# RWKV-7 layer on eight cores: N and Z of the triangular inverse side by side, both from one matmul of 128 columns

## The chip, the cores and the metric

The kernel runs on one Trainium2 chip, on all 8 of its cores, with no traffic between them. Each core takes one prompt sequence of 2,048 tokens and 16 of the 128 sample sequences of 4 tokens each. The metric is the device time of the slowest core in microseconds. A core has a matmul engine (TensorE, PE in the profile, with its weight loads as PEld), VectorE (DVE), ScalarE (ACT), GpSimd (POOL) and SyncE (SP), which starts transfers. Each engine works through its own list of instructions in order and waits on semaphores. Matmul results go to PSUM, 8 banks of 512 float32 per partition, and ACT or DVE carries them to SBUF.

## The reference

One layer computes a projection `h @ w_in`, a convolution branch, an RWKV-7 branch, their gated merge and a feed-forward part. The change lies in the RWKV-7 branch, whose recurrence over tokens is, per head with 64 x 64 state:

```python
def step(s, inp):
    r_t, w_t, k_t, v_t, kk_t, a_t = inp
    sk = jnp.einsum('bhvk,bhk->bhv', s, kk_t)
    s = (s * w_t[:, :, None, :]
         - sk[..., None] * (kk_t * a_t)[:, :, None, :]
         + v_t[..., None] * k_t[:, :, None, :])
    return s, jnp.einsum('bhvk,bhk->bhv', s, r_t)
```

The kernel does this in chunks of 64 tokens. Within a chunk the tokens depend on each other through a strictly triangular 64 x 64 matrix N per head, and the chunk needs the inverse of I - N, applied to its right-hand side. As N to the power 64 is zero, the inverse is a product of (I + N to the power 2^k), built up by squaring.

## The kernel before

**Passes and stages.** The prompt is cut into 4 passes of 512 tokens, each 8 chunks of 64. A pass runs, in this order: projections (`lora`, `decays`, `elem`), the WKV stage (`wkv`), in pass 0 the samples, group norm, gates, convolution, output projections and the feed-forward part. Every engine has a program of its own with the same sequence of steps.

**The inverse.** Two heads lie on the 128 partitions, eight such pairs (`KC`) along the columns, so that each 64-token product for all 16 heads is 16 matmuls of 64 x 64 by 64 columns, one per half of the partitions and pair, into one PSUM bank (512 columns); each matmul has its own weight load. AA holds the transposed power A (the side that is loaded as weights), NN the power N, ZZ the running sum Z. Level 0 makes `a2` (the next A) and `n2` (the next N). Levels 1 to 3 make `a2`, `n2` and `zz` (A times Z), level 4 `a2` and `zz`, level 5 `zz` alone. ACT copies `a2` into AA (L900) and `n2` into NN (L903); DVE adds `zz` to the former Z (L1230). Z of level 0, N plus the identity, is made on POOL (L1500). Products and their bank come from `product` (L495 is its matmul); chunk 8, the samples, has one level only.

**The order.** `wkv_order` lays three chunks over each other. In round t, here called a tick, it runs: level 0 of chunk t, level 3 of chunk t-1, RX of chunk t-2 (`state_x`, L519 and L521), level 1 of t, level 4 of t-1, the scores of t+1 (L464 and L466, five banks, masked by DVE at L1218 and L1221 in the order B0, B1, C, K0, K1), the tokens of t-1 (L479, transposes, copied by ACT), RU of t-2 (`state_u`, L530), level 2 of t, level 5 of t-1, and RY of t-2 (`state_y`, L542 to L552, then Hadd and Hb on DVE at L1235 and L1237). A full tick is 448 matmuls: 48 for the scores (32 of them with 128 columns), 48 transposes, 224 for the inverse, 32 for RX, 16 for RU and 80 for RY.

**Banks.** `bank` hands out the 8 PSUM banks in turn. Before PE writes into one, it waits for the event that its former user named, which is the copy or sum that reads it last. A tick takes 25 of them. Each wait is an instruction of its own on PE's list, left out if the same semaphore was already seen at that value.

Of the kernel before, what the change touches and what calls it, by code (L numbers as in the profile page):

```python
# [7 lines left out]
F32 = mybir.dt.float32  # L8
BF16 = mybir.dt.bfloat16
# [11 lines left out]
KC = 8  # L21
# [94 lines left out]
class Counts:  # L116
# [14 lines left out]
    def done(self, name, *key, by=1):  # L131
        s, base = self.sem(name), name.split(":")[0]
        self.total[base] += by
        self.marks[(name,) + key] = self.total[base]
        return s, by
# [4 lines left out]
    def on(self, name, *key):  # L140
        return self.sem(name), self.values.get((name,) + key, 1)
# [22 lines left out]
def emit(nc, values):  # L164
    C = Counts(nc, values)
    on, done = C.on, C.done
# [12 lines left out]
    es = ExitStack()  # L179
# [17 lines left out]
    Hst = sbt("H32", [128, KC, 64], F32)[:]  # L197
    Hb = sbt("Hb", [128, KC, 64], BF16)[:]
    SH = sbt("SH", [128, SHN], BF16)
    psb = [es.enter_context(nc.psum_tensor(f"ps{i}", [128, 512], F32)) for i in range(8)]  # L200

    def cs(name):
        o, n = _COFF[name]
        return cstb[:, o:o + n]

    identb = cs("ident")
    bones, bdiv, eqm, odv, rowm = cs("bones"), cs("bdiv"), cs("eq"), cs("odiv"), cs("rowm")
# [7 lines left out]
    def take(n, dt):  # L215
        n16 = n * (2 if dt == F32 else 1)
        o = arena[0]
        arena[0] += (n16 + 1) // 2 * 2
        assert arena[0] <= SHN, arena[0]
        v = SH[:, o:o + n16]  # L220
        return v.bitcast(F32) if dt == F32 else v

    t3 = lambda k, c, dt: take(k * c, dt).rearrange("p (k c) -> p k c", k=k)
# [20 lines left out]
    arena[0] = inner  # L244
    ych = t3(KC, 576, F32)
    t512 = lambda: take(512, BF16)
    LM, NM, ZZ, AA, NN, tok, X, U = {}, {}, {}, {}, {}, {}, {}, {}
    LM[0], NM[0] = t3(KC, 128, BF16), t3(KC, 128, BF16)
    ZZ[0], AA[2], NN[2] = [t512(), t512()], [t512(), t512()], [t512(), t512()]
    tok[0] = [t512(), t512(), t512()]  # L250
    X[0], U[0] = t512(), t512()
    rest = arena[0]
    for s in (1, 2, 3):
        LM[s], NM[s], ZZ[s] = t3(KC, 128, BF16), t3(KC, 128, BF16), [t512(), t512()]
    for s in (0, 1):
        AA[s], NN[s] = [t512(), t512()], [t512(), t512()]
    tok[1] = [t512(), t512(), t512()]
    X[1], U[1] = t512(), t512()

# [61 lines left out]
    h8 = lambda t: t.rearrange("p (h v) -> p h v", h=8)  # L321
    c64 = lambda ap: ap.rearrange("p (c q) -> p c q", q=64)
    s4 = lambda ap: ap.rearrange("p (s t) -> p s t", t=4)
    bc_mid = lambda ap, n: ap.unsqueeze(1).to_broadcast([ap.shape[0], n, ap.shape[1]])
# [19 lines left out]
    ALL, LO, HI = list(range(8)), [0, 1, 2, 3], [4, 5, 6, 7]  # L344
    SID = [LO, HI]
    half = lambda c: slice(c * 64, c * 64 + 64)
    HALVES = (half(0), half(1))
    KIND = (1, 0, 2)
    tcol = lambda ci: slice(ci * 64, ci * 64 + 64)
    nlev = lambda ci: 1 if ci == 8 else 5  # L350
    nin = lambda ci, lev: NM[ci % 4][:, :, 0:64] if lev == 0 else h8(NN[ci % 3][lev % 2])
    prev_chunk = lambda p, ci: (p, ci - 1) if ci else (p - 1, 7)

    def wkv_order(p):
# [25 lines left out]
    BANK = {}  # L380
# [6 lines left out]
    def pe_program():  # L387
        P, q = nc.tensor, Queue(nc.tensor)
        freed = {b: [] for b in ALL}
        turn = {id(ALL): 0, id(LO): 0, id(HI): 0}  # L390

        def bank(pool, key, *until):


            b = pool[turn[id(pool)] % len(pool)]
            turn[id(pool)] += 1
            for event in freed[b]:
                q.wait_ge(*on(*event))
            freed[b] = list(until)
            BANK[key] = b  # L400
            return b

        def hT_ready(p):
# [79 lines left out]
        def inverse(p, ci, lev):  # L483
            key, last = (p, ci, lev), nlev(ci)
            A_ = h8(AA[ci % 3][lev % 2])
            if lev == 0:
                q.wait_ge(*on("dve.sc", "C", p, ci))
            else:
                q.wait_ge(*on("act.AA", *key))

            def product(name, lhs, rhs, *until):
                k = bank(ALL, (name, *key), *until)
                for kc in range(KC):
                    for hs in HALVES:
                        m = P.matmul(psb[k][hs, kc * 64:(kc + 1) * 64], lhsT=lhs[hs, kc, :], rhs=rhs[hs, kc, :], start=True, stop=True)  # L495
                m.then_inc(*done("pe." + name, *key))

            if lev < last:
                if lev > 0:
                    q.wait_ge(*on("act.NN", *key))  # L500
                product("a2", nin(ci, lev), A_, ("act.AA", p, ci, lev + 1))
                if lev < last - 1:
                    product("n2", A_, nin(ci, lev), ("act.NN", p, ci, lev + 1))
            if lev >= 1:
                if lev == 1:
                    q.wait_ge(*on("pool.Z0", p, ci))
                else:
                    q.wait_ge(*on("dve.ZZ", p, ci, lev - 1))
                product("zz", A_, h8(ZZ[ci % 4][(lev - 1) % 2]), ("dve.ZZ", *key))

        def state_x(p, ci):

# [11 lines left out]
        def state_u(p, ci):  # L524
            pu = bank(ALL, ("pu", p, ci), ("act.U", p, ci))
            q.wait_ge(*on("act.X", p, ci))
            q.wait_ge(*on("dve.ZZ", p, ci, nlev(ci)))
            for kc in range(KC):
                for hs in HALVES:
                    m = P.matmul(psb[pu][hs, kc * 64:(kc + 1) * 64], lhsT=h8(ZZ[ci % 4][1])[hs, kc, :], rhs=h8(X[ci % 2])[hs, kc, :], start=True, stop=True)  # L530
            m.then_inc(*done("pe.pu", p, ci))

        def state_y(p, ci):
# [43 lines left out]
        def samples():  # L577
# [6 lines left out]
            for kc in range(KC + 1):  # L584
                if kc < KC:
                    k = bank(six, ("s0T", kc), ("act.H0T", kc))
                    q.wait_ge(*on("pool.Snb", kc))
                    for j in range(16):
                        for hs in HALVES:
                            m = P.transpose(out=bfv(k)[hs, j * 64:(j + 1) * 64], in_=Snb[kc % 2][hs, j, :], identity=identb[hs, hs])  # L590
                    m.then_inc(*done("pe.s0T", kc))
                if kc > 0:
                    c = kc - 1
# [4 lines left out]
                    for j in range(16):  # L598
                        for hs in HALVES:
                            m = P.matmul(psb[xy[c // 4]][hs, o:o + 128].rearrange("p (x t) -> p x t", x=2)[:, :, 4 * j:4 * j + 4], lhsT=H0T[c % 2][hs, j, :],  # L600
                                         rhs=QR[hs, c, 8, :].rearrange("p (x t) -> p x t", x=2)[:, :, 4 * j:4 * j + 4], start=False, stop=(j == 15 and c % 4 == 3))
                    m.then_inc(*done("pe.xy", c))
            k = bank(six, ("sXT",), ("act.X", 0, 8))
            q.wait_ge(*on("act.sXT", 1))
            for kc in range(KC):
                for hs in HALVES:
                    m = P.transpose(out=bfv(k)[hs, kc * 64:(kc + 1) * 64], in_=XT[hs, kc, :], identity=identb[hs, hs])
            m.then_inc(*done("pe.sXt"))
            pu = bank(six, ("pu", 0, 8), ("act.U", 0, 8))
            q.wait_ge(*on("act.X", 0, 8))  # L610
            q.wait_ge(*on("dve.ZZ", 0, 8, 1))
            for kc in range(KC):
                for hs in HALVES:
                    m = P.matmul(psb[pu][hs, kc * 64:(kc + 1) * 64], lhsT=h8(ZZ[0][1])[hs, kc, :], rhs=h8(X[1])[hs, kc, :], start=True, stop=True)
            m.then_inc(*done("pe.pu", 0, 8))
            q.wait_ge(*on("act.U", 0, 8))
            k = bank(six, ("sy",), ("dve.sy",))
            for kc in range(KC):
                for hs in HALVES:
                    m = P.matmul(psb[k][hs, kc * 64:(kc + 1) * 64], lhsT=U_[hs, kc, :], rhs=NM[0][hs, kc, 64:128], start=True, stop=True)  # L620
            m.then_inc(*done("pe.sy"))
            for kc in range(KC):
                q.wait_ge(*on("dve.hm", kc))
                q.wait_ge(*on("pool.H0W", kc))
                for g in range(2):
                    k = bank(six, ("sS", kc, g), ("act.So", kc, g))
# [6 lines left out]
                    for hs in HALVES:  # L633
                        m = P.matmul(psb[k][hs, :], lhsT=U_[hs, kc, :], rhs=Bhm[hs, g * 8:g * 8 + 8, :], start=False, stop=True)
# [182 lines left out]
    def act_program():  # L817
        A, q = nc.scalar, Queue(nc.scalar)
# [76 lines left out]
            A.copy(out=V_, in_=bfv(BANK[("tokV", p, ci)])[:, 0:512]).then_inc(*done("act.tok", "V", p, ci))  # L895

        def inverse(p, ci, lev):
            if lev < nlev(ci):
                q.wait_ge(*on("pe.a2", p, ci, lev))
                A.copy(out=AA[ci % 3][(lev + 1) % 2], in_=psb[BANK[("a2", p, ci, lev)]][:]).then_inc(*done("act.AA", p, ci, lev + 1))  # L900
            if lev < nlev(ci) - 1:
                q.wait_ge(*on("pe.n2", p, ci, lev))
                A.copy(out=NN[ci % 3][(lev + 1) % 2], in_=psb[BANK[("n2", p, ci, lev)]][:]).then_inc(*done("act.NN", p, ci, lev + 1))  # L903

        def wkv(p):
            for step, ci, lev in wkv_order(p):
# [219 lines left out]
    def dve_program():  # L1126
        V, q = nc.vector, Queue(nc.vector)
# [94 lines left out]

        def inverse(p, ci, lev):
            if lev >= 1:
                q.wait_ge(*on("pe.zz", p, ci, lev))
                if lev == 1:
                    q.wait_ge(*on("pool.Z0", p, ci))
                else:
                    q.wait_ge(*on("dve.ZZ", p, ci, lev - 1))
                V.tensor_tensor(out=ZZ[ci % 4][lev % 2], in0=psb[BANK[("zz", p, ci, lev)]][:], in1=ZZ[ci % 4][(lev - 1) % 2], op=ALU.add).then_inc(*done("dve.ZZ", p, ci, lev))  # L1230

        def state(p, ci):
            q.wait_ge(*on("pe.ph", p, ci))
# [211 lines left out]
    def pool_program():  # L1445
        G, q = nc.gpsimd, Queue(nc.gpsimd)
# [49 lines left out]
        def wkv(p):  # L1496
            for step, ci, lev in wkv_order(p):
                if step == "S":
                    q.wait_ge(*on("dve.sc", "B1", p, ci))
                    G.tensor_tensor(out=h8(ZZ[ci % 4][0]), in0=NM[ci % 4][:, :, 0:64], in1=bc_mid(eqm, 8), op=ALU.add).then_inc(*done("pool.Z0", p, ci))  # L1500
                elif step == "RY":
                    q.wait_ge(*on("dve.Hb", p, ci))
                    G.tensor_tensor(out=Hst, in0=Hst, in1=bc_last(WC[:, :, ci], 64), op=ALU.mult).then_inc(*done("pool.H", p, ci))
# [269 lines left out]
```

## Time and profile before

| what | us |
|---|---|
| median of the 2 runs shown | 2493.29 (2467.1 to 2519.49) |
| the profiled execution, its time | 2406.98 |
| its span, first to last instruction, slowest core (6) | 2405.9 |
| spans of the 8 cores | 2385.0 to 2405.9 |
| granted TensorE clock, mean of a core | 0.860 to 0.868 |
| busy in the span: PE, DVE, ACT, POOL | 1761.6, 1132.3, 947.2, 481.4 |
| the four WKV stages together | 504.5 |

The page of the profile gives the share of busy time of each engine over the span, the chain of work that ended last, the costliest groups of instructions by line, and the transfers. A group says how long its instructions were busy, the mean of one, and how long the engine stood idle just before them, with the one that ended the wait. "issue" stands for idle time in which the engine waited for nothing that the profile shows. Matmuls overlap, so the mean of one is longer than the time from one to the next.

### The profile page before, as it was taken

The numbers are of one execution on the slowest core, as the hardware profiler recorded it, in microseconds if no ns is written. First come the engines' busy times: TensorE is split into PE (matmuls) and PEld (weight loads), VectorE is DVE, ScalarE is ACT, GpSimd is POOL, SyncE is SP. The second block draws the span as 40 slices with busy tenths as digits, with TensorE's granted clock in tenths as the row PEclk, the third lists the DMA queues.
The fourth block names the chain that finished last, engine by engine and source line by source line (L and its number), as shares of the span: only waits on it lengthen the run. The fifth ranks groups of instructions, "written<-read, shape, count | busy, mean of one in ns | idle before, by whom it ended". The sixth has DMA issues, their size and how long they took to land.

```text
span 2405.9 us, 57159 instructions; the slowest of 8 cores (2385.0 to 2405.9 us)
## 1 busy us (share of the span) xinstructions
PE 1761.6 (73%) x22936; PEld 972.8 (40%) x22936; DVE 1132.3 (47%) x1743; ACT 947.2 (39%) x1922; POOL 481.4 (20%) x515
## 2 busy tenths in 40 slices
PE   2746655986898656598698656598598757598598
PEld 1326642543443246343243246343244236343243
DVE  2785426153422965525332965515342875425331
ACT  3635524332424445423333535423342535533231
POOL 2231141113111311113211321112211321111310
PEclk9878855998899878699799969699799978799799
DMA  8232033954988430093799530094599630184598
GB/s 146 36 45 38 4 89 83 152 123 70 166 130 156 53 55 5 3 166 63 118 164 179 72 54 5 2 143 86 89 171 158 83 54 5 42 127 83 79 144 140
DMA packets 235632, 215.60 MB, mean 90 GB/s; under 512 B 39472, under 2 KB 225968, under 8 KB 235343
## 3 DMA queue, kind: packets, MB, share of 16 engines
q0 software_dynamic: 179760, 154.61, 45.9%
q1 hardware_dynamic: 55615, 57.35, 8.6%
q8 instruction: 188, 3.08, 0.5%
q14 instruction: 69, 0.57, 0.1%
HBM read 341.87 MB, written 15.27 MB: 148 GB/s over the span
## 4 chain that ended last, share of the span: by engine, by line
PE 54%; DVE 15%; issue 13%; ACT 8%; DMA 8%; POOL 1%; DVEq 0%; SPq 0%; ACTq 0%; POOLq 0%
PE ps L416 13%; PE ps L786 10%; PE ps L762 9%; PE ps L495 5%; PE ps L719 4%; DMA wball<-w_in 3%; PE ps L466 2%; DMA wball<-w_out 2%; PE ps L745 1%; PE ps L479 1%; DVE SH L1173 1%; ACT SH L826 1%; DVE SH L1392 1%; DVE SH L1133 1%; DVE SH L1187 1%
## 5 line engine op out<-in xcount | busy, mean ns | idle before, releaser
L416 PE MATMUL ps<-hT,wball 128*128 128x512 bf16 (+2 forms) x2320 | 455.2, 357 | 44.2 <-DMA wball<-w_in 23.7
L416 PEld LDWEIGHTS ps<-hT,wball 128*128 128x128 bf16 x2320 | 203.2, 101 | 289.4 <-issue 94.0
L762 PE MATMUL ps<-SH,wball 128*128 128x512 bf16 (+1 forms) x1280 | 238.2, 349 | 7.5 <-ACT SH L1065 5.6
L786 PE MATMUL ps<-wball,SH 128*128 128x512 bf16 (+1 forms) x1088 | 237.2, 379 | 0.0
L495 PE MATMUL ps<-SH 64*64 64x64 bf16 x7200 | 164.7, 204 | 87.9 <-issue 78.9
L495 PEld LDWEIGHTS ps<-SH 64*64 64x64 bf16 x7200 | 150.7, 120 | 96.1 <-issue 94.7
L1230 DVE TENSOR_TENSOR SH<-ps,SH 128x512 bf16<-128x512 f32 x161 | 107.7, 689 | 173.4 <-PE ps L495 172.2
L762 PEld LDWEIGHTS ps<-SH,wball 128*128 128x128 bf16 x1280 | 109.3, 99 | 132.3 <-issue 18.0
L786 PEld LDWEIGHTS ps<-wball,SH 128*128 128x128 bf16 (+1 forms) x1088 | 105.9, 98 | 130.3 <-issue 6.3
L1400 DVE TENSOR_TENSOR SH<-ps,SH 128x512 bf16<-128x512 f32 (+1 forms) x160 | 91.9, 595 | 133.1 <-ACT SH L1078 132.9
L416 PE MATMUL ps<-SH,wball 128*128 128x512 bf16 (+1 forms) x640 | 123.1, 355 | 23.8 <-ACT SH L1047 23.2
L1078 ACT ACTIVATE SH<-ps 128x512 f32<-128x512 f32 (+1 forms) x160 | 80.1, 521 | 141.9 <-PE ps L762 139.4
L900 ACT CAST SH<-ps 128x512 bf16<-128x512 f32 x161 | 96.3, 599 | 95.5 <-PE ps L495 95.1
L719 PE MATMUL ps<-SH 128*64 128x512 bf16 x1024 | 116.1, 379 | 2.4 <-ACT SH L1030 1.2
L1473 POOL DMA_DIRECT2D wball<-w_in x84 | 74.6, 895 | 215.2 <-PE ps L416 156.5
L1415 DVE TENSOR_TENSOR SH<-ps,gain 128x512 f32<-128x512 f32 (+1 forms) x34 | 23.4, 688 | 199.7 <-ACT SH L1099 199.7
L440 PE MATMUL ps<-SH,cstb_sb 128*128 128x512 bf16 x80 | 29.9, 403 | 107.1 <-ACT SH L868 56.4
L745 PE MATMUL ps<-wball,merged 128*128 128x512 bf16 (+1 forms) x272 | 74.3, 435 | 45.6 <-DMA wball<-w_out 42.6
L1099 ACT ACTIVATE SH<-ps 128x512 f32<-128x512 f32 (+1 forms) x34 | 20.3, 597 | 204.5 <-PE ps L786 204.5
L416 PEld LDWEIGHTS ps<-SH,wball 128*128 128x128 bf16 x640 | 55.4, 100 | 90.7 <-issue 35.4
L826 ACT ACTIVATE SH<-ps,pneg 128x512 f32<-128x512 f32 (+1 forms) x130 | 77.5, 615 | 30.5 <-PE ps L416 19.9
L1132 DVE SCALAR_TENSOR_TENSOR SH<-plast,pcolt,SH 128x1 bf16<-128x1 f32 (+1 forms) x104 | 49.7, 477 | 82.9 <-ACT plast L828 82.5
(222 smaller groups left out, 3124.5 us busy)
## 6 DMA issues: line engine op xcount, KB each, us to landing
wball<-w_in POOLq DMA_DIRECT2D x32, 1024.0 KB, 12.5
wball<-w_up POOLq DMA_DIRECT2D x32, 1024.0 KB, 13.6
wball<-w_dn POOLq DMA_DIRECT2D x32, 1024.0 KB, 9.8
wball<-w_in POOLq DMA_DIRECT2D x52, 512.0 KB, 10.8
xs<-x_p SPq DMA_DIRECT2D x24, 512.0 KB, 10.5
SH<-SH SPq DMA_DIRECT2D x64, 135.5 KB, 3.4
gain<-gains SPq DMA_DIRECT2D x16, 512.0 KB, 8.8
wball<-w_ro POOLq DMA_DIRECT2D x8, 1024.0 KB, 10.5
```

The costliest lines, as they stand in the source:

```text
L416: m = P.matmul(psb[bs[si]][:, 0:c1 - c0], lhsT=w[:, k, oc * 128:(oc + 1) * 128], rhs=rhs[:, k, c0:c1], start=(k == 0), stop=(k == nk - 1))
L495: m = P.matmul(psb[k][hs, kc * 64:(kc + 1) * 64], lhsT=lhs[hs, kc, :], rhs=rhs[hs, kc, :], start=True, stop=True)
L719: m = P.matmul(psb[k][cq * 64:cq * 64 + 64, 0:512], lhsT=Dt[kc % 2][:, g * 2 + cq, :], rhs=U4[kc // 2 % 2][:, kc % 2, cq, 2 * g:2 * g + 51 ...
L745: m = P.matmul(psb[k][0:r, :], lhsT=merged[:, kc, b * 128:b * 128 + r], rhs=wt("wout", p, hf)[:, kc, :], start=(kc == 0), stop=(kc == KC - 1))
L762: m = P.matmul(psb[k][:, 0:c1 - c0], lhsT=w[:, kc, oc * 128:(oc + 1) * 128], rhs=h2T[:, kc, c0:c1], start=(kc == 0), stop=(kc == KC - 1))
L786: m = P.matmul(psb[ks[b]][0:r, :], lhsT=aT[:, fg * 8 + f, b * 128:b * 128 + r], rhs=w[:, f, :], start=(fg == 0 and f == 0), stop=(fg == 3 ...
L826: m = A.activation(out=dst[:, c0:c1], in_=pv[:, 0:c1 - c0], func=AF.Identity, scale=omu(rc))
L900: A.copy(out=AA[ci % 3][(lev + 1) % 2], in_=psb[BANK[("a2", p, ci, lev)]][:]).then_inc(*done("act.AA", p, ci, lev + 1))
L1078: A.activation(out=rtmp[oc % 2][:, c0:c1], in_=psb[BANK[("up", p, i, oc, si)]][:, 0:c1 - c0], func=AF.Relu).then_inc(*done("act.relu", p, ...
L1230: V.tensor_tensor(out=ZZ[ci % 4][lev % 2], in0=psb[BANK[("zz", p, ci, lev)]][:], in1=ZZ[ci % 4][(lev - 1) % 2], op=ALU.add).then_inc(*done ...
L1400: V.tensor_tensor(out=aT[:, i * 4 + oc, c0:c1], in0=psb[BANK[("up", p, i, oc, si)]][:, 0:c1 - c0], in1=rtmp[oc % 2][:, c0:c1], op=ALU.mult ...
L1473: G.dma_start(out=dst, in_=source[stage](i)).then_inc(*done(f"dma.w{h % 6}", stage, p, i, by=16))
```

## The change

N and Z of one chunk now lie side by side in one tile NZ, 8 blocks of 128 columns: 64 of N, 64 of Z. There are two such tiles for each of four chunks, in turns by level. At levels 1 to 3 (`joint`) one product `nz` of 16 matmuls with 128 columns multiplies A with both, into two neighbouring PSUM banks, and takes the place of `n2` and `zz`. It waits for A, N and Z together, and it is issued ahead of `a2`, which was first before. ACT copies N out of every 128 columns of the two banks, then A. DVE adds Z from the other 64 columns; it waits for ACT's copy, as both read the same banks. `pair` takes two banks from the ring, from an even one on, and leaves one out if it must. PSUM is declared as one tensor for that. Levels 0, 4 and 5 keep their products.

```diff
-    psb = [es.enter_context(nc.psum_tensor(f"ps{i}", [128, 512], F32)) for i in range(8)]
+    psall = es.enter_context(nc.psum_tensor("psall", [128, 4096], F32))
+    psb = [psall[:, i * 512:(i + 1) * 512] for i in range(8)]
...
+    zof = lambda ci, lev: NZ[ci % 4][(lev + 1) % 2][:, :, 64:128]
+    joint = lambda ci, lev: 1 <= lev < nlev(ci) - 1
+    two = lambda b: psall[:, b * 512:(b + 2) * 512].rearrange("p (k c) -> p k c", c=128)
...
+        def pair(key, *until):
+            turn[id(ALL)] += turn[id(ALL)] % 2
+            b = bank(ALL, key, *until)
+            bank(ALL, (*key, "upper"), *until)
+            return b
...
-                product("a2", nin(ci, lev), A_, ("act.AA", p, ci, lev + 1))
-                if lev < last - 1:
+                if not joint(ci, lev):
+                    product("a2", nin(ci, lev), A_, ("act.AA", p, ci, lev + 1))
+                if lev == 0 and last > 1:
                     product("n2", A_, nin(ci, lev), ("act.NN", p, ci, lev + 1))
...
-                product("zz", A_, h8(ZZ[ci % 4][(lev - 1) % 2]), ("dve.ZZ", *key))
+                if joint(ci, lev):
+                    k = pair(("nz", *key), ("dve.ZZ", *key))
+                    both = two(k)
+                    for kc in range(KC):
+                        for hs in HALVES:
+                            m = P.matmul(both[hs, kc, :], lhsT=A_[hs, kc, :], rhs=NZ[ci % 4][lev % 2][hs, kc, :], start=True, stop=True)
+                    m.then_inc(*done("pe.nz", *key))
+                    product("a2", nin(ci, lev), A_, ("act.AA", p, ci, lev + 1))
+                else:
+                    product("zz", A_, zof(ci, lev - 1), ("dve.ZZ", *key))
...
+            if joint(ci, lev):
+                q.wait_ge(*on("pe.nz", p, ci, lev))
+                A.copy(out=nin(ci, lev + 1), in_=two(BANK[("nz", p, ci, lev)])[:, :, 0:64]).then_inc(*done("act.NN", p, ci, lev + 1))
...
-                q.wait_ge(*on("pe.zz", p, ci, lev))
+                if joint(ci, lev):
+                    q.wait_ge(*on("act.NN", p, ci, lev + 1))
+                    zz = two(BANK[("nz", p, ci, lev)])[:, :, 64:128]
+                else:
+                    q.wait_ge(*on("pe.zz", p, ci, lev))
+                    zz = h8(psb[BANK[("zz", p, ci, lev)]][:])
...
-                V.tensor_tensor(out=ZZ[ci % 4][lev % 2], in0=psb[BANK[("zz", p, ci, lev)]][:], in1=ZZ[ci % 4][(lev - 1) % 2], op=ALU.add).then_inc(*done("dve.ZZ", p, ci, lev))
+                V.tensor_tensor(out=zof(ci, lev), in0=zz, in1=zof(ci, lev - 1), op=ALU.add).then_inc(*done("dve.ZZ", p, ci, lev))
```

## Rows read from the trace of the kernel before

**Rows 1.** The page: its head, and busy time with share and instructions.
```profile
span 2405.9 us, 57159 instructions; the slowest of 8 cores (2385.0 to 2405.9 us)
...
PE 1761.6 (73%) x22936; PEld 972.8 (40%) x22936; DVE 1132.3 (47%) x1743; ACT 947.2 (39%) x1922; POOL 481.4 (20%) x515
```

**Rows 2.** Busy time by engine in the four WKV stages, columns in the first line.
```profile
core 6: us, PE busy (x) PEld busy (x) DVE busy (x) ACT busy (x) POOL busy (x), PEclk, DMA share, GB/s
173.10:302.70 129.60, 85.66 (x3712) 81.41 (x3712) 64.77 (x102) 64.73 (x124) 17.75 (x16) 0.83 0.19 28
856.00:980.50 124.50, 83.69 (x3584) 78.96 (x3584) 61.07 (x96) 63.24 (x120) 16.59 (x15) 0.82 0.18 29
1405.30:1531.20 125.90, 84.08 (x3584) 79.39 (x3584) 61.47 (x96) 63.18 (x120) 16.59 (x15) 0.80 0.19 29
1954.30:2078.80 124.50, 82.45 (x3584) 77.51 (x3584) 61.27 (x96) 63.04 (x120) 16.59 (x15) 0.84 0.20 29
```

**Rows 3.** Waits in the second WKV stage: us in total, times, longest.
```profile
DVE SH L1230 <- PE ps L495: 44.6, 25, 3.4
PEld ps L495 <- issue: 27.5, 18, 4.0
```

**Rows 4.** Timeline at the lower clock: start, us, engine, line, what, count, [idle before].
```profile
927.96 0.49 PE L495 MATMUL ps<-SH 64*64 64x64 bf16 x12 [1.75 <-issue]
...
929.23 1.28 DVE L1221 TENSOR_TENSOR SH<-ps,cstb_sb 128x512 bf16<-128x512 f32 x2
...
929.61 1.07 PE L466 MATMUL ps<-SH,gbuf 64*64 64x128 bf16 x16
930.45 0.67 PE L479 MATMUL ps<-cstb_sb,gbuf 64*64 64x64 bf16 x16
930.89 0.64 PE L479 MATMUL ps<-cstb_sb,merged 64*64 64x64 bf16 x16
```

**Rows 5.** Chain of work that ended last, first stage: start, us, what.
```profile
253.16 1.40 issue
256.88 1.42 issue
260.59 1.76 issue
```

**Rows 6.** The page, DMA queues of instructions: packets, MB, share of 16 engines.
```profile
q8 instruction: 188, 3.08, 0.5%
q14 instruction: 69, 0.57, 0.1%
```

**Rows 7.** The same in the second WKV stage alone (856.0 to 980.5).
```profile
q8 instruction: 29, 0.48, 1.5%
```

**Rows 8.** Timeline of PE at full clock, scores and tokens.
```profile
943.74 0.49 PE L466 MATMUL ps<-SH,gbuf 64*64 64x128 bf16 x11 [1.03 <-issue]
944.04 0.44 PE L479 MATMUL ps<-cstb_sb,gbuf 64*64 64x64 bf16 x16
944.29 0.44 PE L479 MATMUL ps<-cstb_sb,merged 64*64 64x64 bf16 x16
```

**Rows 9.** Timeline at the end of the second stage, where single chains show.
```profile
973.96 0.69 DVE L1237 TENSOR_TENSOR Hb<-H,SH 128x512 bf16<-128x512 f32 x1
974.80 0.26 PE L519 MATMUL ps<-SH 64*64 64x64 bf16 x2 [1.81 <-DVE Hb L1237]
...
975.59 0.27 PE L521 MATMUL ps<-Hb,SH 64*64 64x64 bf16 x2
975.96 0.59 ACT L913 CAST SH<-ps 128x512 bf16<-128x512 f32 x1 [3.14 <-PE ps L521]
```

**Rows 10.** Costliest groups: busy, mean ns | idle before, and its releaser.
```profile
L1230 DVE TENSOR_TENSOR SH<-ps,SH 128x512 bf16<-128x512 f32 x161 | 107.7, 689 | 173.4 <-PE ps L495 172.2 <-DVE SH L1230 0.8
L900 ACT CAST SH<-ps 128x512 bf16<-128x512 f32 x161 | 96.3, 599 | 95.5 <-PE ps L495 95.1
L1221 DVE TENSOR_TENSOR SH<-ps,cstb_sb 128x512 bf16<-128x512 f32 x132 | 84.9, 682 | 5.6 <-PE ps L466 5.0
```

More of the change, by code:

```diff
@@ L246, in emit @@
     t512 = lambda: take(512, BF16)
-    LM, NM, ZZ, AA, NN, tok, X, U = {}, {}, {}, {}, {}, {}, {}, {}
+    LM, NM, NZ, AA, tok, X, U = {}, {}, {}, {}, {}, {}, {}
     LM[0], NM[0] = t3(KC, 128, BF16), t3(KC, 128, BF16)
-    ZZ[0], AA[2], NN[2] = [t512(), t512()], [t512(), t512()], [t512(), t512()]
+    NZ[0], AA[2] = [t3(KC, 128, BF16), t3(KC, 128, BF16)], [t512(), t512()]
     tok[0] = [t512(), t512(), t512()]
@@ L253, in emit @@
     for s in (1, 2, 3):
-        LM[s], NM[s], ZZ[s] = t3(KC, 128, BF16), t3(KC, 128, BF16), [t512(), t512()]
+        LM[s], NM[s], NZ[s] = t3(KC, 128, BF16), t3(KC, 128, BF16), [t3(KC, 128, BF16), t3(KC, 128, BF16)]
     for s in (0, 1):
-        AA[s], NN[s] = [t512(), t512()], [t512(), t512()]
+        AA[s] = [t512(), t512()]
     tok[1] = [t512(), t512(), t512()]
@@ L350, in emit @@
     nlev = lambda ci: 1 if ci == 8 else 5
-    nin = lambda ci, lev: NM[ci % 4][:, :, 0:64] if lev == 0 else h8(NN[ci % 3][lev % 2])
+    nin = lambda ci, lev: NM[ci % 4][:, :, 0:64] if lev == 0 else NZ[ci % 4][lev % 2][:, :, 0:64]
+    zof = lambda ci, lev: NZ[ci % 4][(lev + 1) % 2][:, :, 64:128]
+    joint = lambda ci, lev: 1 <= lev < nlev(ci) - 1
+    two = lambda b: psall[:, b * 512:(b + 2) * 512].rearrange("p (k c) -> p k c", c=128)
     prev_chunk = lambda p, ci: (p, ci - 1) if ci else (p - 1, 7)
@@ L529, in state_u @@
                 for hs in HALVES:
-                    m = P.matmul(psb[pu][hs, kc * 64:(kc + 1) * 64], lhsT=h8(ZZ[ci % 4][1])[hs, kc, :], rhs=h8(X[ci % 2])[hs, kc, :], start=True, stop=True)
+                    m = P.matmul(psb[pu][hs, kc * 64:(kc + 1) * 64], lhsT=zof(ci, nlev(ci))[hs, kc, :], rhs=h8(X[ci % 2])[hs, kc, :], start=True, stop=True)
             m.then_inc(*done("pe.pu", p, ci))
@@ L613, in samples @@
                 for hs in HALVES:
-                    m = P.matmul(psb[pu][hs, kc * 64:(kc + 1) * 64], lhsT=h8(ZZ[0][1])[hs, kc, :], rhs=h8(X[1])[hs, kc, :], start=True, stop=True)
+                    m = P.matmul(psb[pu][hs, kc * 64:(kc + 1) * 64], lhsT=zof(8, 1)[hs, kc, :], rhs=h8(X[1])[hs, kc, :], start=True, stop=True)
             m.then_inc(*done("pe.pu", 0, 8))
@@ L900, in inverse @@
                 A.copy(out=AA[ci % 3][(lev + 1) % 2], in_=psb[BANK[("a2", p, ci, lev)]][:]).then_inc(*done("act.AA", p, ci, lev + 1))
-            if lev < nlev(ci) - 1:
+            if lev < nlev(ci) - 1 and not joint(ci, lev):
                 q.wait_ge(*on("pe.n2", p, ci, lev))
-                A.copy(out=NN[ci % 3][(lev + 1) % 2], in_=psb[BANK[("n2", p, ci, lev)]][:]).then_inc(*done("act.NN", p, ci, lev + 1))
+                A.copy(out=nin(ci, lev + 1), in_=h8(psb[BANK[("n2", p, ci, lev)]][:])).then_inc(*done("act.NN", p, ci, lev + 1))
         def wkv(p):
@@ L1499, in wkv @@
                     q.wait_ge(*on("dve.sc", "B1", p, ci))
-                    G.tensor_tensor(out=h8(ZZ[ci % 4][0]), in0=NM[ci % 4][:, :, 0:64], in1=bc_mid(eqm, 8), op=ALU.add).then_inc(*done("pool.Z0", p, ci))
+                    G.tensor_tensor(out=zof(ci, 0), in0=NM[ci % 4][:, :, 0:64], in1=bc_mid(eqm, 8), op=ALU.add).then_inc(*done("pool.Z0", p, ci))
                 elif step == "RY":
```

## Prediction

> **What bounds the kernel now.** I read the page first: over the whole span PE is the busiest engine, with 22,936 matmuls and as many weight loads [rows 1]. That says little here, because the change touches one stage only. So I took the busy time of each engine in the four stretches from the first score product to the last state product of a pass, one WKV stage per pass. They last 129.6, 124.5, 125.9 and 124.5 us, 504.5 us together, and in the second PE is busy for 83.7 us, VectorE (DVE) for 61.1 and ScalarE (ACT) for 63.2 [rows 2]. No engine fills the stage, so something makes PE wait. The view of waits in the second stage names it: PE's weight loads at L495 stood idle 18 times, 27.5 us in all, with the releaser "issue", which means that nothing the profile shows released them [rows 3]. DVE at L1230, the Z sums, in turn waited 44.6 us for those products: PE is late, not DVE.
>
> The timeline shows what these stops are. At 927.96, after a stop of 1.75 us, PE goes on with a run of 12 matmuls at L495 [rows 4]. A product there is 16 matmuls, so the stop fell inside one, where there is no semaphore to wait for. On the chain of waits three such stops end at 254.56, 258.28 and 262.35 us: 3.7 and 4.1 us apart, 3.9 on average [rows 5]. A fixed beat without a semaphore points to the supply of instructions. The page counts 188 packets, 3.08 MB, on an instruction queue: 16.4 KB each. All instructions together, 57,159 in 3.08 + 0.57 MB, come to 64 bytes each, so a packet holds 256, or about 125 pairs of load and matmul with their waits [rows 1, 6]. PE's 45,872 loads and matmuls over 188 packets are 244, so this queue is PE's. In the second stage it moved 29 packets [rows 7]; that stage has 3,584 pairs [rows 2], 7,168 instructions, 28 packets. 124.5 us over 29 packets is 4.3 us each, with the start and the tail of the stage in it. I conclude that in mid-stage PE gets 256 instructions every 3.9 us and does them in less. **The stage is bound by the number of PE's instructions.**
>
> **The change part by part.** *Instructions removed.* At levels 1 to 3 the products n2 and zz, 32 matmuls and 32 loads, become nz, 16 and 16 of 128 columns. 8 chunks x 3 levels x 4 passes = 96 places, each 32 instructions fewer: 3,072, or 12.0 packets, 3 in each pass. At 3.9 us each: **-46.8 us**. Waits on PE stay about 26 in a tick (one round of the chunk pipeline), as I count them with the new banks.
>
> *PE time.* In full clock 16 matmuls of 64 columns follow each other in 0.25 us (944.04 to 944.29) and 11 of 128 columns in 0.30, 0.44 for 16 [rows 8]; at the lower clock 0.44 (930.45 to 930.89) and 0.84 [rows 4]. So two products in one save 0.06 or 0.04 us, 5.8 us over 96 at most. It is hidden while supply binds, so I don't add it.
>
> *The longer chain.* Before, DVE adds to Z straight from zz. Now the add waits for ACT's copy of N out of the same banks. From a level's first matmul to Z ready: before 0.75 (three products) + 0.3 (last matmul to the copying engine, 975.59 to 975.96 [rows 9]) + 0.69 [rows 10] + 0.15 (974.65 to 974.80 [rows 9]) = 1.9 us; after 0.44 + 0.3 + 0.60 (L900 [rows 10]) + 0.1 + 0.69 + 0.15 = 2.3. A2 now comes behind nz, and its copy behind N's; both are ready before Z. Queued behind the waiting add on DVE are the sum of level 4 and the five masks of the next chunk.
>
> *Banks.* A pair starts at an even bank, so a tick takes 26 places in the ring of eight instead of 25. By my count nz of level 2 then waits for the mask of C, its a2 for K0, and level 5's zz for K1; before, these were B0 for a2, C for zz and K0. That is one mask later, 0.64 us (two take 1.28 at 929.23 [rows 4]).
>
> *Does supply still bind?* A tick has 448 pairs and 26 waits, 922 instructions, 3.60 packets, 14.1 us; after, 826, 3.23 packets, 12.6 us. PE's own work at full clock: before 416 x 0.0156 + 32 x 0.0275 = 7.4 us, after 320 x 0.0156 + 80 x 0.0275 = 7.2. Waits without any supply gap: some 1.1 us for the masks (five of 0.64 = 3.2, against 2 us of PE work in scores, tokens and U) and 0.6 for Hb, so 9.1; after, 0.4 for the later Z and 0.64 for the later mask come on top: about 10. Both lie under 12.6, so the longer chain is **hidden in the supply gaps** and costs nothing; without that cover it would cost 1 us x 32 ticks = 32 us. At the lower clock it is different: PE's work is 416 x 0.0275 + 32 x 0.0525 = 13.1 before and 13.0 after, over 12.6: PE itself binds, with part of the waits. The granted clock of the stages is 0.80 to 0.84 [rows 2]; of two levels, 1.2 and 2.4 GHz, 0.82 means some 36% of the time at the lower. I take a loss of 0.7 us a tick there (0.4 for the work alone, 1.0 with waits) and 0.1 elsewhere, as waits fall unevenly on packets: 0.32 us x 32 = 10.1 us. The last chunk's level 3 stands in the tail of each pass, where chains bind: 4 x 0.4 = 1.6.
>
> *Strided copies.* ACT and DVE now read 64 of every 128 columns over two banks. No row shows that shape. The nearest, L1221, reads PSUM by blocks with a repeated mask in 0.68 us against 0.69 for the flat L1230 [rows 10]: I take nothing; if each of 192 took 0.1 us more, it would lie under the same cover. Z0 on POOL only writes elsewhere.
>
> Sum: -46.8 + 10.1 + 1.6 = **-35 us**. Ends: no loss, -47; 1.5 us lost a tick at the lower clock and 0.5 elsewhere (0.86 x 32 = 27.5, with the tail 29), -18.
>
> **A rule that speaks against it.** The stops come at a fixed beat inside products [rows 4, 5], so I hold the supply for the bound. The Trainium skill (Runtime: NRT & Kernel Launch, section Instruction fetch mechanics) agrees on refills of 16 KiB, 256 instructions, and the trace's 16.4 KB bears that out; but it calls the cost of crossing such a boundary "mostly hidden", which would leave the change with the first rival's saving below. The trace does not bear that out in these stages.
>
> **Rivals.** (1) The stops are not per instruction, and only PE's work shrinks: at most -5.8 us. For it: the number of packets alone proves no cause. Against it: the beat and the stops inside products. Chance 0.12. (2) The other side: Z behind N's copy becomes the beat of the stage. If PE stands still at each of the 96 places until Z is ready, 2.3 - 0.7 = 1.6 us, a tick gets 3 x 1.6 = 4.8 us; with 10 us of its own it would still end near 15, and slower by 2% (48 us, 1.5 us a tick) begins at 15.6 us. At the lower clock, 13.0 + 4.8 = 17.8 us, so with that clock for the whole stage: +3.7 x 32 = +118 us. Against it: between a joint level of a chunk and its next one PE has 1.2 to 2.6 us of other products (64 to 144 matmuls). Chance 0.05. (3) Supply saves the full 12 packets and denser work raises the granted clock: with packets at 4.06 us apart (the wider spacing above), -49 us, 2.0%. Chance 0.13. The forecast has the remaining 0.70.
>
> **How the numbers follow.** 2406.98 - 35 = 2372 us for a run like the profiled one, 0.9855 of it. The two runs shown have a median of 2493.29, 3.6% over the profiled execution, which itself is 2.4% under the faster of them; the ratio carried to that median gives 2457 us. The forecast's own range, -18 to -47, is there 2445 to 2475. As runs of one kernel lie that far apart, the range takes in a run at the profiled level with the full saving, 2358, and at the upper end rival 1 at the median, 2488. Faster by over 2% (about what a measurement of this kernel can tell from no change): 0.13 from rival 3. Within 2%: 0.70 + 0.12 = 0.82. Slower: 0.05.
>
> **What would show it.** In the profile after: 176 instruction packets instead of 188 and 3 fewer in each WKV stage; each stage 8 to 12 us shorter; stops of "issue" still there, some 3.9 us apart, but shorter; busy time of ACT and DVE unchanged. If the stages keep their length while 12 packets are gone, supply was not the bound (rival 1). If waits of PE at the joint step on DVE or ACT take the place of "issue", rival 2 holds. I would be wrong most easily in the loss at the lower clock.

## The result and the profile after

The kernel with the change takes 2360.86 us, median of eleven runs; the kernel before, on the same chip, 2404.37 us, median of ten. The ratio is **0.9818 [0.979, 0.9845]**, some 44 us less. Seven of these ten lie between 2401.68 and 2412.15 us, near the profiled execution before (2406.98); the two that gave the 2493.29 us are among the other three, which were disturbed, and the ratio goes by undisturbed runs alone.

The page of the kernel after, its head, busy times and the queues of instructions (packets, MB, share of 16 engines):
```profile
span 2360.7 us, 54068 instructions; the slowest of 8 cores (2338.4 to 2360.7 us)
...
PE 1754.3 (74%) x21400; PEld 951.3 (40%) x21400; DVE 1133.8 (48%) x1743; ACT 949.9 (40%) x1922; POOL 481.2 (20%) x515
...
q8 instruction: 176, 2.88, 0.5%
q14 instruction: 69, 0.57, 0.1%
```
Against [rows 1, 6], 1,536 matmuls and as many loads are gone, and twelve packets of q8, 188 to 176. DVE's and ACT's busy times stand where they stood; PE's fell by only 7 us. The span fell by 45.

Busy time by engine in the four WKV stages after, columns in the first line:
```profile
core 7: us, PE busy (x) PEld busy (x) DVE busy (x) ACT busy (x) POOL busy (x), PEclk, DMA share, GB/s
172.00:289.40 117.40, 81.91 (x3328) 76.59 (x3328) 65.13 (x102) 65.34 (x124) 17.72 (x16) 0.88 0.21 31
848.00:960.50 112.50, 77.50 (x3200) 72.11 (x3200) 61.00 (x95) 63.37 (x120) 16.59 (x15) 0.88 0.20 32
1392.70:1504.10 111.40, 76.88 (x3200) 71.37 (x3200) 60.90 (x95) 63.16 (x120) 16.58 (x15) 0.90 0.18 31
1927.40:2037.40 110.00, 77.99 (x3200) 72.62 (x3200) 60.89 (x95) 63.24 (x120) 16.59 (x15) 0.87 0.18 31
```
Together 451.3 us against 504.5 in [rows 2]. The slowest core is another one there, and cores differ by some us, so I also took the four stages on each of the eight cores, from the same first and last products: 499.0 us on average before, 453.3 after. These 45.7 us account for the whole gain: the mean span of the eight cores fell by 44.9 (2395.3 to 2350.4). The granted clock in the stages, 0.80 to 0.84 before, is now 0.87 to 0.90.

Waits in the second stage (us in total, times, longest), and q8 in the same stretch:
```profile
DVE SH L1259 <- ACT SH L921: 33.0, 21, 3.9
...
PEld psall L506 <- issue: 12.9, 12, 2.7
PE psall L506 <- issue: 9.7, 8, 2.6
...
PEld psall L526 <- issue: 4.8, 10, 1.2
```
```profile
q8 instruction: 26, 0.43, 1.5%
```
L495 of before is now L506 (`product`) and L526 (the joint product `nz`). The loads' stops of "issue" at these lines fell from 27.5 us [rows 3] to 12.9 + 4.8, and the stage has 26 packets for 29 [rows 7]. DVE's Z sum (now L1259) waits for ACT's copy of N (L921) where it waited for PE: the longer chain is there. Over all lines and the four stages, on the six cores whose matmul records are complete, PE's own stops of "issue" fell from 125.8 to 74.2 us a core, its waits for ACT and DVE rose from 43.6 to 64.2, and its busy time fell from 330.5 to 313.9.

The chain of work that ended last, in the second stage (start, us, what):
```profile
923.30 1.24 issue
...
927.25 1.27 issue
...
931.15 1.38 issue
```
These stops end at 924.54, 928.52 and 932.53 us, 3.98 and 4.01 apart. The beat is that of [rows 5]; a stage just has fewer of them.

The trace also shows at which instruction the stops stand. I numbered PE's loads, matmuls and waits in the order of its list. On the same six cores, 550 of PE's 551 stops of "issue" in the four stages before, and 418 of 468 after, come at number 184 to 191 of every 256, whatever product is there. Those of over 0.4 us end 1.3 to 1.5 us (four in five of them; median 1.4) after a packet of q8 has landed. So in these stages PE stops about once per packet, and goes on a fixed time after one has landed.

Costliest groups after (busy, mean ns of one, then idle before and its releaser):
```profile
L1259 DVE TENSOR_TENSOR SH<-psall,SH 128x512 bf16<-128x512 f32 x161 | 107.0, 689 | 146.8 <-ACT SH L921 134.0 <-PE psall L506 12.3 <-DVE SH L1259 0.4
...
L924 ACT CAST SH<-psall 128x512 bf16<-128x512 f32 x161 | 93.9, 606 | 63.8 <-PE psall L506 63.7
...
L921 ACT CAST SH<-psall 128x512 bf16<-128x512 f32 x96 | 57.9, 603 | 34.4 <-PE psall L526 33.9
```
The sums of Z, 96 of the 161 now strided, take 689 ns on average as before; the copy of N, always strided, takes 603, and the flat copies of [rows 10] took 599. Reading 64 of every 128 columns over two banks costs nothing here.

### The profile page after: what moved, and what is told of

Its sections match the earlier page's. It is cut to its first block, busy times and chain, and to the rows that moved or that the text cites. A ratio compares the mean times of both kernels' runs of the same rounds, so it can differ in the third digit from the quotient of the medians.

```text
span 2360.7 us, 54068 instructions; the slowest of 8 cores (2338.4 to 2360.7 us)
## 1 busy us (share of the span) xinstructions
PE 1754.3 (74%) x21400; PEld 951.3 (40%) x21400; DVE 1133.8 (48%) x1743; ACT 949.9 (40%) x1922; POOL 481.2 (20%) x515
## 3 DMA queue, kind: packets, MB, share of 16 engines
q0 software_dynamic: 179760, 154.61, 46.8%
## 4 chain that ended last, share of the span: by engine, by line
PE 53%; DVE 16%; issue 11%; ACT 10%; DMA 7%; POOL 1%; DVEq 0%; SPq 0%; ACTq 0%; POOLq 0%
PE psall L427 15%; PE psall L807 10%; PE psall L783 9%; PE psall L740 4%; DMA wball<-w_in 2%; PE psall L477 2%; PE psall L526 2%; PE psall L506 2%; DMA wball<-w_out 2%; PE psall L766 1%; DMA wball<-w_up 1%; ACT SH L847 1%; DVE SH L1197 1%; DVE SH L1421 1%; PE psall L490 1%
## 5 line engine op out<-in xcount | busy, mean ns | idle before, releaser
L427 PE MATMUL psall<-hT,wball 128*128 128x512 bf16 (+2 forms) x2320 | 468.4, 364 | 28.2 <-DVE SH L1184 9.4
L427 PEld LDWEIGHTS psall<-hT,wball 128*128 128x128 bf16 x2320 | 207.2, 103 | 282.1 <-issue 93.0
L783 PE MATMUL psall<-SH,wball 128*128 128x512 bf16 (+1 forms) x1280 | 237.4, 348 | 10.5 <-ACT SH L1089 5.4
L807 PE MATMUL psall<-wball,SH 128*128 128x512 bf16 (+1 forms) x1088 | 237.2, 379 | 0.0
L1259 DVE TENSOR_TENSOR SH<-psall,SH 128x512 bf16<-128x512 f32 x161 | 107.0, 689 | 146.8 <-ACT SH L921 134.0
L783 PEld LDWEIGHTS psall<-SH,wball 128*128 128x128 bf16 x1280 | 108.9, 99 | 135.1 <-issue 20.3
L807 PEld LDWEIGHTS psall<-wball,SH 128*128 128x128 bf16 (+1 forms) x1088 | 105.9, 99 | 130.3 <-issue 6.3
L427 PE MATMUL psall<-SH,wball 128*128 128x512 bf16 (+1 forms) x640 | 123.7, 357 | 23.9 <-ACT SH L1071 23.3
L1102 ACT ACTIVATE SH<-psall 128x512 f32<-128x512 f32 (+1 forms) x160 | 80.3, 522 | 143.6 <-PE psall L783 142.6
L506 PE MATMUL psall<-SH 64*64 64x64 bf16 x4128 | 104.9, 199 | 33.0 <-issue 26.9
L740 PE MATMUL psall<-SH 128*64 128x512 bf16 x1024 | 116.1, 379 | 3.2 <-DMA SH<-SH 1.9
L451 PE MATMUL psall<-SH,cstb_sb 128*128 128x512 bf16 x80 | 29.5, 399 | 116.1 <-ACT SH L889 66.4
L506 PEld LDWEIGHTS psall<-SH 64*64 64x64 bf16 x4128 | 92.5, 116 | 38.8 <-issue 37.5
L1123 ACT ACTIVATE SH<-psall 128x512 f32<-128x512 f32 (+1 forms) x34 | 20.3, 598 | 204.4 <-PE psall L807 204.4
L427 PEld LDWEIGHTS psall<-SH,wball 128*128 128x128 bf16 x640 | 55.6, 101 | 91.1 <-issue 36.2
```

Of the source, the lines that this page charges most:

```text
L427: m = P.matmul(psb[bs[si]][:, 0:c1 - c0], lhsT=w[:, k, oc * 128:(oc + 1) * 128], rhs=rhs[:, k, c0:c1], start=(k == 0), stop=(k == nk - 1))
L740: m = P.matmul(psb[k][cq * 64:cq * 64 + 64, 0:512], lhsT=Dt[kc % 2][:, g * 2 + cq, :], rhs=U4[kc // 2 % 2][:, kc % 2, cq, 2 * g:2 * g + 51 ...
L783: m = P.matmul(psb[k][:, 0:c1 - c0], lhsT=w[:, kc, oc * 128:(oc + 1) * 128], rhs=h2T[:, kc, c0:c1], start=(kc == 0), stop=(kc == KC - 1))
L807: m = P.matmul(psb[ks[b]][0:r, :], lhsT=aT[:, fg * 8 + f, b * 128:b * 128 + r], rhs=w[:, f, :], start=(fg == 0 and f == 0), stop=(fg == 3 ...
L1102: A.activation(out=rtmp[oc % 2][:, c0:c1], in_=psb[BANK[("up", p, i, oc, si)]][:, 0:c1 - c0], func=AF.Relu).then_inc(*done("act.relu", p, ...
L1259: V.tensor_tensor(out=zof(ci, lev), in0=zz, in1=zof(ci, lev - 1), op=ALU.add).then_inc(*done("dve.ZZ", p, ci, lev))
```

## The experiments

Two theories explain a gain of this size: fewer instructions to supply (the forecast), or less work on PE and another order of waits (rivals 1 and 2). Ratios are against the kernel before.

**The same columns in twice the instructions.** Banks, waits and order of the change are kept; only `nz` is again two matmuls of 64 columns with a load each.

```diff
-                        for hs in HALVES:
-                            m = P.matmul(both[hs, kc, :], lhsT=A_[hs, kc, :], rhs=NZ[ci % 4][lev % 2][hs, kc, :], start=True, stop=True)
+                        for part in (slice(0, 64), slice(64, 128)):
+                            for hs in HALVES:
+                                m = P.matmul(both[hs, kc, part], lhsT=A_[hs, kc, :], rhs=NZ[ci % 4][lev % 2][hs, kc, part], start=True, stop=True)
```


> The changed kernel with nz issued as two matmuls of 64 columns, N and Z apart, each with its own weight load; banks, waits, copies and order stay. Supply theory (PE gets 256 instructions every 3.9 us in the WKV stages): 3,072 instructions are back, 188 packets again, the four stages together back from some 453 to 499 us, time that of the kernel before, ratio 1.00. Rival, only PE's column time was saved: at most 96 x 0.06 = 5.8 us over the changed kernel, ratio 0.984.

Measured: **0.9977 [0.9956, 0.9999]**. The page and the four stages of this kernel:
```profile
q8 instruction: 188, 3.08, 0.5%
```
```profile
172.70:300.20 127.50, 84.87 (x3712) 79.30 (x3712) 65.24 (x103) 65.86 (x124) 17.75 (x16) 0.86 0.19 29
860.20:986.60 126.40, 83.17 (x3584) 77.97 (x3584) 61.16 (x96) 63.26 (x120) 16.59 (x15) 0.82 0.18 29
1411.00:1537.70 126.70, 86.08 (x3584) 80.99 (x3584) 61.03 (x95) 63.05 (x120) 16.59 (x15) 0.80 0.16 27
1961.20:2081.40 120.20, 80.57 (x3584) 75.67 (x3584) 61.21 (x96) 63.59 (x120) 16.59 (x15) 0.87 0.17 29
```
Twelve packets are back, the stages average 497.0 us over the cores (499.0 before), and nearly all of the gain is gone. In the second stage the loads' stops at the inverse's two lines come to 29.5 us, near the 27.5 of before the change:
```profile
PEld psall L527 <- issue: 18.6, 16, 2.5
...
PEld psall L506 <- issue: 10.9, 9, 3.0
```
The granted clock is back too, at 0.80 to 0.87. Layout, banks and the later sum, which this run keeps, bring next to no gain by themselves.

**The chain alone.** The kernel before, with the change's waits and order at levels 1 to 3: the products wait for A, N and Z first, `a2` comes last, ACT copies N ahead of A, and DVE's sum waits for that copy.

```diff
             if lev < last:
                 if lev > 0:
                     q.wait_ge(*on("act.NN", *key))
-                product("a2", nin(ci, lev), A_, ("act.AA", p, ci, lev + 1))
+                if late:
+                    q.wait_ge(*(on("pool.Z0", p, ci) if lev == 1 else on("dve.ZZ", p, ci, lev - 1)))
+                else:
+                    product("a2", nin(ci, lev), A_, ("act.AA", p, ci, lev + 1))
...
+            if late:
+                product("a2", nin(ci, lev), A_, ("act.AA", p, ci, lev + 1))
...
```


> The kernel before with the waits and the order of the change at levels 1 to 3, and nothing else of it: n2 and zz ahead of a2 and behind a wait for A, N and Z together, ACT copies N ahead of A, DVE's sum waits for ACT's copy of N. The list of PE stays as long as before. Supply theory: the longer chain lies in the supply gaps, ratio 1.000, within 0.4%. Rival, the chain sets the beat: about 1 us a tick, 32 us, ratio 1.013.

Measured: **0.9987 [0.9961, 1.0014]**, stages 497.4 us. With the old number of instructions the longer chain is hidden: PE waits 5.6 us more for ACT and DVE (43.6 to 49.2 a core over the four stages), and its stops of "issue" are shorter by more than that (125.8 to 112.7).

**The chain longer still.** The change, with DVE's sum waiting for the copy of A, which ACT makes behind N's: Z is 0.48 us later at 96 places, 46 us if nothing hid it.

```diff
-                    q.wait_ge(*on("act.NN", p, ci, lev + 1))
+                    q.wait_ge(*on("act.AA", p, ci, lev + 1))
```


> The changed kernel with DVE's sum at levels 1 to 3 waiting for ACT's copy of A as well, which comes 0.48 us behind that of N: Z is later at 96 places. Supply theory with cover to spare: no change, ratio 0.982. The forecast's loss at the lower clock: a third of 96 x 0.48 us, 15 us, ratio 0.988. Rival, the chain is the bound already: 46 us, ratio 1.00.

Measured: **0.9837 [0.9799, 0.9875]**; the intervals of the two ratios overlap, but the stages lengthened from 453.3 to 464.3 us on average. A quarter of the 46 us shows. PE's waits grew by 16.0 us a core and its stops of "issue" shrank by 14.1; the lower clock level, 22% of the stages in the change, has 27% here. So after the change the supply gaps still cover most of such a delay, and no longer all of it.

**Instructions of another kind.** The change, with a wait that has long been met ahead of each of the 32 matmuls of `nz` and `a2` at the 96 places: 3,072 instructions that do nothing.

```diff
...
+                            P.wait_ge(*on("act.AA", *key))
                             m = P.matmul(both[hs, kc, :], lhsT=A_[hs, kc, :], rhs=NZ[ci % 4][lev % 2][hs, kc, :], start=True, stop=True)
```


> The changed kernel with a wait on a semaphore value long reached ahead of each of the 32 matmuls of nz and a2 at 96 places: 3,072 instructions without any work, inside the WKV stages. Supply theory: 12 more packets, 188 again, +47 us over the changed kernel, ratio 1.00. Rival, matmuls and loads themselves were what cost: ratio 0.982 to 0.985.

Measured: **1.0979 [1.0941, 1.1016]**, 2649.22 us: a miss for both theories. The timeline of PE, the sixteen matmuls of one `nz`, first in this kernel and then in the change:
```profile
1010.23 2.22 PE L529 MATMUL psall<-SH 64*64 64x128 bf16 x16
```
```profile
920.85 0.63 PE L526 MATMUL psall<-SH 64*64 64x128 bf16 x16
```
Sixteen waits add 1.59 us, 99 ns each, with a granted clock of 1.00 in both stretches. Over the whole kernel it is 288 us for 3,072, 94 ns each, in which are also the twelve packets (188 again) and a lower granted clock (some 0.80 for 0.87). At 3.9 us for 256 an instruction's place in a packet is 15 ns; a wait costs far more than that, so this run says nothing on supply.

**The same number, in another stage.** The change, with 1,536 matmuls of 512 columns in the up and gate products cut into two of 256, each with its load: 3,072 instructions more where a matmul is long.

```diff
...
-                    for kc in range(KC):
-                        m = P.matmul(psb[k][:, 0:c1 - c0], lhsT=w[:, kc, oc * 128:(oc + 1) * 128], rhs=h2T[:, kc, c0:c1], start=(kc == 0), stop=(kc == KC - 1))
+                    for h0 in range(c0, c1, 256):
+                        h1 = min(h0 + 256, c1)
+                        for kc in range(KC):
+                            m = P.matmul(psb[k][:, h0 - c0:h1 - c0], lhsT=w[:, kc, oc * 128:(oc + 1) * 128], rhs=h2T[:, kc, h0:h1], start=(kc == 0), stop=(kc == KC - 1))
```


> The changed kernel with 1,536 matmuls of 512 columns outside the WKV stages (all of the up projection and of both merge gates) cut into two of 256, each with its own load: as many instructions more as the split of nz put back, 188 packets, but where a packet lasts 25 us and more. Supply theory: the place decides, so at most a few us over the changed kernel, ratio 0.982 to 0.987. Rival, an instruction costs its price wherever it stands: +46 us, ratio 1.00.

Measured: **0.9887 [0.9847, 0.9927]**, with 188 packets again, and a profiled span of 2362.3 us against 2360.7 (mean of the eight cores 2351.0 against 2350.4). The WKV stages stay at 452.9 us. By the two ratios 17 us come back (0.9887 - 0.9818 of 2404), with the extra matmuls' own time in them, against 38 in the first experiment: more than the few us expected, though the interval reaches down to 0.9847, and the profiled executions show hardly any. Which of the two is nearer stays open; both are well under 38. Where an instruction stands decides what its supply costs: it shows in the stage of small matmuls.

**One level instead of three.** `nz` at level 2 alone, four packets fewer than before.

```diff
-    joint = lambda ci, lev: 1 <= lev < nlev(ci) - 1
+    joint = lambda ci, lev: nlev(ci) > 1 and lev == 2
...
```


> The changed kernel with the joint product at level 2 only; levels 1 and 3 make n2 and zz apart as before. 1,024 instructions fewer than before, 4 packets, 184. Supply theory: a third of the gain, 4 x 3.9 = 15.6 us, ratio 0.9935. Rival, the gain lies in a bank or wait that only the full change moves: 1.000 or 0.982.

Measured: **0.9963 [0.9938, 0.9989]**, 9 us, less than the 15.6 that I expected; 0.9935 lies just outside. The profiled execution has a span of 2390.1 us, 15.8 under that of before, and its stages are 17.9 us shorter on average. The stages follow the packets; why the timed runs give less is open.

**Waits carried by the matmul.** What the wait instructions cost led to this: the change, with the last pending wait of PE put on the matmul behind it. PE has 741 wait instructions instead of 2,325, in the WKV stages 357 instead of 828.

```diff
+class Held(Queue):
...
+    def wait_ge(self, sem, value):
+        if self.passed.get(sem.name, 0) < value:
+            self.passed[sem.name] = value
+            self.held = [h for h in self.held if h[0].name != sem.name] + [(sem, value)]
+
+    def start(self, op, args, kw):
+        held, self.held = self.held, []
+        for h in held[:-1]:
+            self.engine.wait_ge(*h)
+        m = op(*args, **kw)
+        if held:
+            m.wait_op(*held[-1], "sem-ge")
+        return m
...
-        P, q = nc.tensor, Queue(nc.tensor)
+        q = Held(nc.tensor)
+        P = q
```


> The changed kernel with PE's last pending wait carried by the matmul behind it instead of an instruction of its own: 741 waits instead of 2,325, 170 packets instead of 176, the same products in the same order. Supply theory: of the 6.2 packets some 2.5 to 3 lie in the WKV stages, 10 to 12 us off, ratio 0.977. If a wait also stops PE by some 90 ns of its own, as the run with a wait ahead of every matmul suggests, more: up to 0.965. Rival, supply no longer binds after the change: 0.982.

Measured: **0.972 [0.9702, 0.9738]**, 2333.44 us. The page, and the four stages of the slowest core:
```profile
q8 instruction: 170, 2.79, 0.5%
```
```profile
172.00:283.10 111.10, 78.96 (x3328) 73.37 (x3328) 64.81 (x103) 65.01 (x124) 17.78 (x16) 0.90 0.21 31
839.90:948.40 108.50, 75.02 (x3200) 69.79 (x3200) 61.05 (x96) 63.01 (x120) 16.64 (x15) 0.89 0.20 33
1372.70:1479.60 106.90, 76.14 (x3200) 70.53 (x3200) 61.18 (x96) 63.05 (x120) 16.61 (x15) 0.88 0.20 34
1898.90:2005.50 106.60, 76.05 (x3200) 70.48 (x3200) 61.13 (x96) 62.85 (x120) 16.61 (x15) 0.88 0.20 34
```
The stages take 433.1 us against 451.3. The 471 waits removed there are 1.8 packets, 7 us by the beat; the other 11 us are more than supply explains.

**Its supply, put back.** The same, with `nz` split in two at 15 places: 480 instructions, about the 471 that were taken away.

```diff
...
+                    apart = lev == 2 and ci < (4 if p < 3 else 3)
...
+                        for part in (slice(0, 64), slice(64, 128)) if apart else (slice(0, 128),):
```


> The kernel with PE's waits carried by matmuls (the run e7_fused, 0.972), with nz split in two at 15 places in all (level 2, the first 4 chunks of passes 0 to 2 and 3 of pass 3): 480 instructions put back, about the 471 waits that e7_fused took out of the WKV stages. If e7_fused gained by the number of instructions alone, what it gained in the stages (22 us) is lost again: ratio 0.981. If a wait mainly costs PE time of its own, only the packets come back, 480 / 256 x 3.9 = 7.3 us: ratio 0.975.

Measured: **0.9724 [0.9704, 0.9744]**. Timed from the first mask on DVE to the last copy of y on ACT, the stages take 448.3 us in the change, 426.0 with carried waits and 433.6 here (four passes, mean over cores). So 7.6 of the 22.3 us come back, one packet's beat for each 256 instructions; the other 14.7, some 31 ns for each of the 471 waits, go with the waits as such. The whole time does not show these 7.6 us: it is that of the run before (0.972), and 0.975 lies just outside the interval.

**All three engines.** Waits of ACT and DVE carried by their instructions too.

```diff
-        A, q = nc.scalar, Queue(nc.scalar)
+        q = Held(nc.scalar)
+        A = q
...
-        V, q = nc.vector, Queue(nc.vector)
+        q = Held(nc.vector)
+        V = q
```


> The run e7_fused with the waits of ACT and DVE carried by their instructions as well, so that every copy and sum starts one instruction sooner; PE's list is that of e7_fused. Supply theory: PE's instructions set the stages, nothing more to gain there, ratio 0.970 to 0.973. Rival, after the fusing the chain through ACT and DVE binds: 0.05 us or more on some 25 round trips a tick, 0.965 and less.

Measured: **0.9542 [0.9524, 0.9561]**, 2296.06 us, the best version. Its four stages, on the slowest core:
```profile
162.10:272.00 109.90, 78.27 (x3304) 72.74 (x3306) 64.44 (x103) 64.33 (x123) 17.72 (x16) 0.89 0.21 31
840.20:946.40 106.20, 74.68 (x3200) 69.32 (x3200) 60.88 (x96) 62.70 (x120) 16.58 (x15) 0.90 0.23 34
1368.10:1475.10 107.00, 72.69 (x3200) 67.38 (x3200) 60.77 (x96) 63.10 (x120) 16.58 (x15) 0.93 0.20 33
1885.50:1989.50 104.00, 70.03 (x3200) 64.52 (x3200) 60.97 (x96) 63.11 (x120) 16.58 (x15) 0.98 0.20 34
```
427.1 us (the first window ends 0.8 us before the last product), some 6 under the kernel with PE's waits carried. From the first to the last product on all cores it is 430.6 us on average against 432.2, while the mean span of the cores fell by 36 (2321.9 to 2285.7). So nearly all of this further gain lies outside the WKV stages. The ratio is the rival's, but not the place that it gave; which stage has the gain was not taken apart.

## Why the prediction was right and where it was wrong

*What bounds the stage: right.* The stops kept their beat, 3.9 to 4.0 us, they stand at the same place of every 256 instructions, and the stage shrank by three packets. The first experiment, which changes only the number of instructions, undid the gain. The Trainium skill (Runtime: NRT & Kernel Launch, section Instruction fetch mechanics) has refills of 256 instructions, which agrees with the packets and the places of the stops here. That the cost of crossing to the next block is "mostly hidden", as the same section of the Trainium skill has it, does not hold in these stages, where twelve packets more, at the same columns, are 43.7 us of stage time (497.0 - 453.3); it fits the up and gate products better, where the same twelve brought 17 us by the ratios and 1.6 by the profiled span.

*Instructions removed, -46.8 us: right, and its nearness to 45.7 us partly luck.* 188 to 176 packets. The price of 3.9 us holds at full clock alone. Between two such places in the list, the first block and the last five of a stage left out, a block of 256 instructions took 4.18 us on average before and 4.25 after: wholly at full clock 3.91 and 4.01, wholly at the lower level 4.78 (57 blocks) and 5.96 (20). Twelve blocks of 4.18 us are 50.2; the 80 that are left on a core lost some 5 of it. At the lower level fewer than half of the blocks have the stop even before the change, so the sum's 14.1 us of supply over 13.1 of work did not describe them.

*PE time, banks and strided copies at nothing: right.* Sixteen matmuls of 128 columns take 0.45 us (920.85 to 921.30, where the next product starts) for the 0.44 of the estimate; the copies as above.

*The longer chain hidden: right, with less to spare than I thought.* The second experiment shows it hidden at the old instruction count; the third, that a further 0.48 us costs a quarter of itself. In the change itself PE's waits for ACT and DVE grew by 20.6 us a core, where the forecast had 11.7 us of loss; 51.6 us less of stops and 16.6 less of busy time outweigh them. Of the busy time, the prediction's 5.8 us for wider matmuls is the smaller part.

*The loss at the lower clock, 10.1 us, with 1.6 in the tail: the step that failed.* The stages lost 1.1 us of the 46.8 (45.7 measured) instead of 11.7. The term took the share of the lower level from before, some 36%. Of the time of the stages over all cores, 33% was at the lower level before and 22% after; with `nz` split again it is 33%, with one joint level 28%. So the premise changed with the change, as rival 3 had it. In the blocks above the share fell from 27% to 15%. Had it stayed, the 80 blocks after would have been some 13 to 18 us longer on a core (by a straight line through all blocks, or by 5.96 against 4.01 us alone). That is an estimate, as no run holds the clock fixed. By it the loss would have been about the forecast's or more, and it was the share, carried over from before, that the term had wrong. The forecast's ratio of 0.9855 lies just outside the interval; -35 us should have been -44.

*Carrying the ratio to 2493.29 us: wrong, and the largest error.* This step of "How the numbers follow" put the forecast at 2457 us, above what the kernel before takes in seven of its ten runs. The measured 2360.86 lies within 2358 to 2488 only because the lower end was drawn at the profiled level with the full saving. On the scale of the profiled execution the forecast was 2372, against 2361.76 of the profiled execution after. I had noted that this execution lay 2.4% under the faster of the two runs, and still took their median for the level.

*The rivals.* Rival 1 falls with the first experiment and the places of the stops. Rival 2 falls with the shorter stages, though its sign, waits of PE on ACT and DVE in place of "issue", came in part. Of rival 3, the full saving and the risen clock came true; its 2.0% stays just inside the interval, whose centre is 1.8%, so whether the gain is over 2% these runs leave open.

## What to carry to other kernels

Where a stage consists of many small matmuls and the stops of "issue" come at a fixed beat inside products, count the instructions: a wider matmul over the same weights pays by what it takes out of the stream, and a somewhat longer chain behind it can be free as long as stops are left to hide it. Number the instructions of the list: stops at one place of every 256 tell supply from a wait. Look for separate wait instructions next and let the matmul or the copy carry them. Where a profiled execution and a handful of times lie apart by more than the effect, give the forecast on the scale of the one that the sum was made on.

## What I had not expected of the hardware

- A wait that has long been met costs PE 94 to 99 ns where it stands between small matmuls, more than the load and matmul behind it (0.45 us for 16 pairs is 28 ns each). The waits taken off PE's list in the WKV stages gave back some 31 ns each beyond their supply.
- Carrying waits instead of issuing them brought 0.9818 to 0.972 with PE alone and to 0.9542 with ACT and DVE: 66 us by these ratios, more than the change itself.
- The granted clock in the stages rose to 0.87 to 0.90 with the twelve packets gone, and to 0.98 in one stage of the last kernel, while PE's busy time in a stage fell from about 84 to 77 and 70 us.
